# Transposing the parameters inside the first matmul unit, and writing the bias table behind the first up phase

## The chip, the core and the metric

The kernel runs on one core of one Trainium2 chip. The metric is the device time of one execution in microseconds (us); of several runs the median is given.

## What is computed

Two blocks run one after the other on 512 tokens of width 1024, all in float32. The first block has two layers of feed-forward, mixer, feed-forward; the second is a scan mixer with a mixture of experts. The change touches only the start of the first block: the first feed-forward and what prepares the mixer behind it.

```python
D_MODEL, SEQ, DEPTH, D_FF = 1024, 512, 2, 2816

def _swiglu(x, wg, wu, wd):
    return (jax.nn.silu(x @ wg) * (x @ wu)) @ wd

def first_block(x, rel_bias, ...):
    band_bias, valid = _band_bias_and_mask(rel_bias, x.shape[1])
    for l in range(DEPTH):
        h = 0.5 * _swiglu(x, ffn_w_gate[l, 0], ffn_w_up[l, 0], ffn_w_down[l, 0])
        x = _layernorm(ALPHA * x + h, ln_g[l, 0], ln_b[l, 0])
        h = _mixer(x, ..., band_bias, valid)
        x = _layernorm(ALPHA * x + h, ln_g[l, 1], ln_b[l, 1])
        h = 0.5 * _swiglu(x, ffn_w_gate[l, 1], ffn_w_up[l, 1], ffn_w_down[l, 1])
        x = _layernorm(ALPHA * x + h, ln_g[l, 2], ln_b[l, 2])
    return x
```

`band_bias` holds, for 8 heads, the bias of 128 queries against 256 keys. It depends only on the distance of query and key, so one row of 128 values a head, shifted by one place from query to query, gives all of it. Attention in the mixer is its only reader.

## The kernel before, in words

**Queues.** Each engine runs its own hand-written program in order: TensorE (PE), VectorE (DVE), ScalarE (ACT), GpSimd (POOL) and SyncE (SP), which issues nearly all loads. Engines wait for each other on counted semaphores. A wait holds everything behind it on that engine.

**Start.** SP loads x and the weights of the first two pairs of units into a ring of four slots. ACT and POOL issue some 30 small loads of parameter rows into `rows`. PE transposes x (L458, 32 transposes) and ACT copies the result into `xT`. Then PE waits for `rows_in` and `more_rows` (L461, L462), transposes the parameter rows (L464 to L468, 6 transposes into PSUM bank 4), waits for `oh_in` and makes the table's row of 8 x 128 values with one matmul (L471, bank 5). DVE, meanwhile, makes the sums of the first weights (`first_sums(0, 0)`, L1120 to L1125) and of x (`x_sums`, L1043 to L1047, four times), then waits for `par_tr`, copies the parameters out (L1446, L1448), copies the table's row into `erow` (L1452), frees bank set 1, makes the sums of the second unit (`first_sums(0, 1)`), runs a chain of some 30 tiny steps on the decay parameter (`lam`, L1460 to L1483, with one Exp on ACT, L854, in it), and enters the first feed-forward.

**The bias table.** `erow` is 8 partitions of 384 values. ACT writes it 128 times over into a DRAM scratch of 8 x 128 x 384 values (L856, semaphore `e_out`); SP reads it back with a row step of 383 values, which makes the shift, into `band` (L303, semaphore `band_in`). Before the change `erow` lies in a region that `collect_first` for the second unit overwrites, so DVE waits there for `e_out` (L1163). The read-back stands ahead of SP's last pair of up loads. DVE waits for `band_in` at the head of the first mixer (L1382).

**A feed-forward.** The up phase has 11 pairs of units (one unit for the gate, one for the up weights, two slots of the ring). The first pair runs as two units of 28 matmuls of 256 columns (`up_unit`, L554: four steps k of seven matmuls, of which the last four of each step wait for `xs_ready`). DVE takes each of them apart with `collect_first`. From the second pair on a pair is a `fine_unit`: four groups of 14 matmuls of 128 columns (L568) and three of 8 matmuls of 256 columns (L577), with waits for DVE's sums (`sums_ready`, `finer_ready`) and for ACT's copies out of PSUM (`snap_done`). ACT's fourth copy waits for `mult_done`, which DVE gives in `gated` (L1248) behind its sums of the next pair's weights (`coarse_first`, L1190). SP loads a unit's weights when the unit four places before it is done.

The down phase has 16 units of 21 or 14 matmuls (L554). In it lie six chunks of another product, `ada` (the modulation of the second block): SP loads 1 MB (`ada_load`, L262), PE multiplies (`ada_chunk`, L527, behind down units 1, 2, 4, 6, 8 and 10, each waiting for its own load by `ada_in`), ACT copies out (L939), and SP sends the result with four tiny DMAs (L268). SP's order around it is: weights of unit 4, second `ada` load, sends of the first chunk, weights of units 5 and 6, third `ada` load. ACT's last step of the up phase is the Silu of pair 10 (`silu(UP - 1)`, L902).

The recorded matmuls are passes: a float32 matmul shows as two of them, a transpose as one.

Of the kernel before, what the change touches and what calls it, by code (L numbers as in the profile page):

```python
# [13 lines left out]
def first_block_program(nc, d, mem):  # L14
# [10 lines left out]
    L, KT, FT, T = 2, 8, 22, 512  # L25
# [4 lines left out]
    with ctx:  # L30
# [3 lines left out]
        def place(*shape):  # L34
            size = int(np.prod(shape))
            v = arena[:, cursor[0]:cursor[0] + size]
            cursor[0] += size
            assert cursor[0] <= mem["size"], cursor[0]
            if len(shape) == 2:
                return v.rearrange("p (a b) -> p a b", b=shape[1])  # L40
            if len(shape) == 3:
                return v.rearrange("p (a b c) -> p a b c", b=shape[1], c=shape[2])
            return v
# [55 lines left out]
        rows = prob[0].rearrange("p a b -> p (a b)")[:, 0:768].rearrange("p (a b) -> p a b", b=128)  # L99
        onehot = prob[1].rearrange("p a b -> p (a b)")[:, 0:WIN]  # L100
        relb = prob[1].rearrange("p a b -> p (a b)")[:, WIN:WIN + HEADS]
        erow = place(3 * WIN)
        prob += [arena[:, wsum_at:wsum_at + HEADS * 2 * WIN].rearrange("p (a b) -> p a b", b=2 * WIN),
                 place(HEADS, 2 * WIN)]

# [146 lines left out]
        def _(sp):  # L252
# [11 lines left out]
            def ada_send(a):  # L264

                sp.wait_ge(ada_out, a + 1)
                for g in range(4):
                    sp.dma_start(ada_rows[2 * a:2 * a + 2, g, :], ada_part[32 * g:32 * g + 2, :])\  # L268
                      .then_inc(ada_rows_in, 16)
# [16 lines left out]
            def ffn_loads(f):  # L286
                l, s, at = f // 2, f % 2, ffn_at(f)

                def pair(i, g, slot, waits):
                    up_load(l, s, "ffn_w_gate", i, g, slot % SLOTS, waits)  # L290
                    up_load(l, s, "ffn_w_up", i, g + 1, (slot + 1) % SLOTS, waits)

                if f == 0:
                    first_loads()
                else:
                    pair(0, at, at, True)
                    pair(1, at + 2, at + 2, True)
                with sp.Fori(1, UP // 2) as i:
                    for p in range(2):
                        pair(i * 2 + p, i * 4 + (at + 2 * p), at + 2 * p, True)  # L300
                if f == 0:
                    sp.wait_ge(e_out, 16)
                    sp.dma_start(band, bass.AP(scratch.tensor, scratch.offset + WIN - 1,  # L303
                                               [[3 * WIN - 1, 128], [128 * 3 * WIN, HEADS], [1, 2 * WIN]]))\
                      .then_inc(band_in, 16)
                pair(UP - 1, at + 2 * UP - 2, at + 2 * UP - 2, True)
                for u in range(DOWN):
                    g = at + 2 * UP + u
                    q, (k0, n) = u // 4, PARTS[u % 4]
                    sp.wait_ge(unit_done, g - SLOTS + 1)  # L310
                    to = w_blocks(g % SLOTS, n).rearrange("p d k f c -> p d k (f c)")
                    for half in range(2):
                        r = (half * HK + k0) * 128
                        sp.dma_start(to[:, half, :, :],
                                     tiles(d["ffn_w_down"][l, s, r:r + n * 128, q * 256:q * 256 + 256]))\
                          .then_inc(w_ready[g % SLOTS], 16)
                    if u == 2:
                        ada_load(6 * f)
                    if u >= 4 and u % 2 == 0:
                        a = 6 * f + (u - 4) // 2  # L320
                        if a % 6 < 5:
                            ada_load(a + 1)
                        ada_send(a)

            for l in range(L):
                ffn_loads(2 * l)
# [123 lines left out]
        def _(pe):  # L450
# [3 lines left out]
            for j, k in enumerate(NORM_ORDER):  # L454
# [3 lines left out]
                    mm = pe.transpose(bank(6 + j % 2)[:, t * 128:(t + 1) * 128],  # L458
                                      x_tok[:, t, k * 128:(k + 1) * 128], ident)
                mm.then_inc(x_tr, 1)  # L460
            pe.wait_ge(rows_in, 16 * 11)  # L461
            pe.wait_ge(more_rows, 16 * (11 * (L - 1) + 9))  # L462
            for l in range(L):
                pe.transpose(psum[:, 4, l * 132:l * 132 + 70], rows[0:70, 2 * l, :], ident[0:70, 0:70])  # L464
                mm = pe.transpose(psum[:, 4, l * 132 + 70:l * 132 + 132], rows[0:62, 2 * l + 1, :],
                                  ident[0:62, 0:62])
            pe.transpose(psum[:, 4, 264:376], rows[0:112, 4, :], ident[0:112, 0:112])
            mm = pe.transpose(psum[:, 4, 376:424], rows[0:48, 5, :], ident[0:48, 0:48])  # L468
            mm.then_inc(par_tr, 1)
            pe.wait_ge(oh_in, 32)  # L470
            pe.matmul(psum[0:HEADS, 5, 0:WIN], relb[0:32, :], onehot[0:32, :], start=True, stop=True)\  # L471
              .then_inc(e_mm, 1)

            def keep_clock(b, n):

# [67 lines left out]
            def products(b0, wv, sv, k, right, first, last, sums_of=None, only=None):  # L543

                left = ((0, 0, wv[:, 0, k, 0, :], B11), (0, HT, wv[:, 1, k, 0, :], B21),
                        (3, 0, sv[:, 2, k, :], B22), (1, 0, sv[:, 1, k, :], T2),
                        (1, HT, wv[:, 1, k, 1, :], T4), (2, 0, sv[:, 0, k, :], T1),
                        (2, HT, wv[:, 0, k, 1, :], T3))
                for i, (b, c, w, x) in enumerate(left):
                    if only is not None and (x in RAW) != only:  # L550
                        continue
                    if i == 3 and sums_of is not None:
                        pe.wait_ge(xs_ready, sums_of)
                    mm = pe.matmul(psum[:, b0 + b, c:c + HT], w, right(x), start=(first and c == 0),  # L554
                                   stop=last, skip_group_check=True)
                return mm
# [63 lines left out]
            def up_unit(f, m, slot, k_waits):  # L620

                b0 = set_at(f, m)
                wv, sv = w_blocks(slot, 4), w_sums(m, 4)
                for k in range(4):
                    if k_waits:
                        pe.wait_ge(x_ready, (0, 16, 24, 40)[f] + 2 * k + 2)
                    right = {B11: xT[:, k, 0:HT], B21: xT[:, k + 4, 0:HT], B22: xT[:, k + 4, HT:],
                             T1: x_sum[:, 0, k, 0, :], T3: x_sum[:, 0, k, 1, :],
                             T2: x_sum[:, 1, k, 0, :], T4: x_sum[:, 1, k, 1, :]}
                    mm = products(b0, wv, sv, k, right.get, k == 0, k == 3, f * 4 + k + 1 if k_waits else None)  # L630
                mm.then_inc(unit_done, 1)

            def ffn(f):
# [189 lines left out]
        def _(act):  # L823
# [23 lines left out]
            for j, k in enumerate(NORM_ORDER):  # L847
# [4 lines left out]
                           params2[:, 0:16].rearrange("p (w k) -> p w k", w=2), ACT.Silu).then_inc(silu_ok, 1)  # L852
            act.wait_ge(y_in, 1)
            act.activation(lam_y, lam_y, ACT.Exp).then_inc(y_exp, 1)  # L854
            act.wait_ge(e_ok, 1)
            act.dma_start(scratch, erow[0:HEADS, :].unsqueeze(1).to_broadcast([HEADS, 128, 3 * WIN]))\  # L856
               .then_inc(e_out, 16)
            act.wait_ge(consts, 1)

            def early_squares(n):  # L860
# [21 lines left out]
            def ffn(f):  # L882
# [23 lines left out]
                for i in range(1, UP):  # L906
# [18 lines left out]
                    act.wait_ge(unit_done, at + 2 * i + 2)  # L925
                    snapshot(up, b0)
                silu(UP - 1)
                n = f // 2 * 3 + f % 2 * 2
                act.activation(junk, eps_ln, ACT.Sqrt)
                for q in range(4):  # L930
# [106 lines left out]
        def _(dve):  # L1037
# [108 lines left out]
            def collect_first(f, m):  # L1146

                b0 = set_at(f, m)
                ps = psum[:, b0:b0 + 4, :].rearrange("p b (h t) -> p (b h) t", h=2)
                base = snaps_at + 2 * m * 896  # L1150

                def two(at, step):
                    return arena[:, base + at:base + at + 2 * step].rearrange("p (a b) -> p a b", b=step)[:, :, 0:HT]

                def one(at):
                    return words(base + at, HT)

                def twice(at):
                    return one(at).unsqueeze(1).to_broadcast([128, 2, HT])

                dve.wait_ge(first_ready, f * 6 + m + 1)
                if f == 0 and m:
                    dve.wait_ge(e_out, 16)  # L1163
                dve.tensor_tensor(two(0, T), twice(T), ps[:, 1:3, :], ALU.add)
                dve.drain()
                dve.tensor_tensor(two(896, HT), twice(T), ps[:, 4:6, :], ALU.add)
                dve.drain()
                dve.tensor_tensor(one(896), one(896), ps[:, 6, :], ALU.add)
                dve.tensor_tensor(two(HT, 896), twice(896 + HT), ps[:, 3:5, :], ALU.add).then_inc(set_free[m], 1)
# [272 lines left out]
            first_sums(0, 0)  # L1442
            for k in range(4):
                x_sums(k, 2 * k + 2)
            dve.wait_ge(par_tr, 1)
            dve.tensor_copy(params2, psum[:, 4, 264:424]).then_inc(par2_ok, 1)  # L1446
            pv = params.rearrange("p (l c) -> p l c", c=CL)
# [4 lines left out]
            dve.tensor_copy(erow[0:HEADS, WIN:2 * WIN], psum[0:HEADS, 5, 0:WIN]).then_inc(e_ok, 1)  # L1452
            dve.drain()
            dve.sem_inc(set_free[1], 1)
            first_sums(0, 1)


            lam = pv[:, :, LAM:LAM + 2]
# [1711 lines left out]
```

## Time and profile before

| | |
|---|---|
| three runs | 3353.89 us median (3352.18 to 3355.06) |
| profiled execution | 3353.14 us, of which the span is 3351.4 us |
| PE busy | 3213.3 us (96%) |
| DVE, ACT, POOL busy | 54%, 21%, 5% |
| mean granted TensorE clock | 0.99 |
| DMA moved | 460.79 MB, 137 GB/s over the span |

PE is busy nearly all the time, so what counts is where it stands idle or runs at the lower of its two clocks (1.2 instead of 2.4 GHz, shown as 0.50). "Idle before" is the time that the engine did nothing ahead of a row, and the name behind the arrow is what ended it. Times in the timeline count from the start of the span; a merged row gives its first start, its length and how many instructions it holds.

### The profile page before, as it was taken

To read this page: it belongs to the slowest core of one execution; us is meant where nothing else is said; L and a number is where in the kernel's file an instruction comes from. 1 tells how busy PE (TensorE), PEld (TensorE's weight loads), DVE (VectorE), ACT (ScalarE), POOL (GpSimd) and SP (SyncE) were. 2 spreads that over 40 slices of the span, in tenths; PEclk is the share of its full clock that TensorE was granted. 3 is DMA by queue.
4 is the path that set the end of the run, shared out by engine and by line. 5 is a ranking of instruction groups with operands and counts; after the bars stand their busy time and mean duration, and the time that the engine had idled before them with its cause. 6 is when DMAs were issued, how large, how long until landed. Compare 5 with 4: busy or idle time off the path is not lost. (4 is left out here: it accounts for less than half of the span.)

```text
span 3351.4 us, 41174 instructions
## 1 busy us (share of the span) xinstructions
PE 3213.3 (96%) x16777; PEld 2328.2 (69%) x16777; DVE 1809.0 (54%) x2499; ACT 701.7 (21%) x1149; POOL 161.0 (5%) x159
## 2 busy tenths in 40 slices
PE   7999998999999999999999999899999999999997
PEld 6998844599987999864489987555865887333332
DVE  5776357477746777338387753524347655322122
ACT  1221015122101222013222200532564001100001
POOL 1000001000000000001000000100230000000000
PEclk9999999999999999999999999999999999999999
DMA  6333321333342332412323241322112235899998
GB/s 144 92 101 118 111 62 39 83 93 89 94 143 79 89 99 84 150 56 60 82 69 95 83 141 55 96 75 76 56 40 88 88 126 202 322 421 421 421 421 332
DMA packets 422016, 460.79 MB, mean 137 GB/s; under 512 B 33722, under 2 KB 393645, under 8 KB 397004
## 3 DMA queue, kind: packets, MB, share of 16 engines
q1 hardware_dynamic: 418592, 452.23, 40.3%
q10 hardware_dynamic: 1452, 1.67, 0.5%
q0 software_dynamic: 1792, 4.35, 0.3%
q8 instruction: 131, 2.15, 0.3%
q14 instruction: 49, 0.40, 0.0%
HBM read 450.12 MB, written 7.86 MB: 137 GB/s over the span
## 5 line engine op out<-in xcount | busy, mean ns | idle before, releaser
L554 PE MATMUL psum<-arena 128*128 128x256 f32 x2912 | 642.7, 381 | 7.3 <-DVE arena L1047 6.8
L554 PEld LDWEIGHTS psum<-arena 128*128 128x128 f32 x2912 | 548.8, 190 | 102.0 <-issue 14.4
L568 PEld LDWEIGHTS psum<-arena 128*128 128x128 f32 x4480 | 520.8, 192 | 15.8 <-issue 5.0
L568 PE MATMUL psum<-arena 128*128 128x128 f32 x4480 | 522.2, 275 | 8.5 <-ACT arena L891 8.5
L577 PE MATMUL psum<-arena 128*128 128x256 f32 x1920 | 434.3, 379 | 0.0
L577 PEld LDWEIGHTS psum<-arena 128*128 128x128 f32 x1920 | 355.2, 190 | 44.3
L2834 PE MATMUL psum<-arena 128*64 128x512 f32 x1536 | 347.0, 598 | 27.2 <-DMA arena<-in_w_gate_dram 13.9
L2834 PEld LDWEIGHTS psum<-arena 128*64 128x64 f32 x1536 | 112.6, 136 | 251.2 <-issue 248.6
L891 ACT COPY arena<-psum 128x896 f32<-128x896 f32 x160 | 145.2, 907 | 611.1 <-PE psum L568 601.3
L2064 PE MATMUL psum<-arena 128*128 128x256 f32 x1120 | 244.8, 380 | 2.3 <-DVE arena L2490 1.4
L2064 PEld LDWEIGHTS psum<-arena 128*128 128x128 f32 x1120 | 212.9, 190 | 34.3 <-DVE arena L2490 1.8
L742 PE MATMUL psum<-arena 128*128 128x512 f32 x416 | 187.2, 604 | 9.1 <-DVE arena L1390 6.3
L1120 DVE TENSOR_TENSOR arena<-arena 128x384 f32<-128x384 f32 (+1 forms) x72 | 39.1, 543 | 253.3 <-PE psum L554 238.9
L742 PEld LDWEIGHTS psum<-arena 128*128 128x128 f32 x416 | 77.9, 192 | 109.0 <-issue 101.0
L1876 PE MATMUL psum<-arena 128*128 128x512 f32 x320 | 141.8, 595 | 1.7 <-ACT arena L2092 1.7
L1231 DVE TENSOR_TENSOR arena<-arena 128x1024 f32<-128x1024 f32 x40 | 49.0, 1226 | 169.8 <-ACT arena L891 169.8
L1843 PE MATMUL psum<-arena 128*128 128x256 f32 (+1 forms) x384 | 132.4, 504 | 7.9 <-ACT arena L2100 5.1
L3048 DVE TENSOR_TENSOR arena<-arena,psum 128x512 f32<-128x512 f32 x64 | 43.5, 686 | 150.8 <-PE psum L2844 150.7
L1843 PEld LDWEIGHTS psum<-arena 128*128 128x128 f32 x384 | 74.7, 197 | 62.8 <-issue 51.7
L760 PE MATMUL psum<-arena 128*128 128x512 f32 x256 | 111.6, 592 | 1.4 <-ACT arena L962 1.4
L1876 PEld LDWEIGHTS psum<-arena 128*128 128x128 f32 x320 | 59.5, 190 | 71.7 <-issue 70.6
L1370 DVE SCALAR_TENSOR_TENSOR arena<-arena 128x512 f32<-128x512 f32 x132 | 100.1, 800 | 5.3 <-issue 0.4
(454 smaller groups left out, 3347.4 us busy)
## 6 DMA issues: line engine op xcount, KB each, us to landing
arena<-in_w_gate_dram SPq DMA_DIRECT2D x64, 1024.0 KB, 26.5
arena<-in_w_up_dram SPq DMA_DIRECT2D x64, 1024.0 KB, 26.7
arena<-in_w_down_dram SPq DMA_DIRECT2D x64, 1024.0 KB, 27.6
arena<-in_ffn_w_gate_dram SPq DMA_DIRECT2D x88, 512.0 KB, 5.0
arena<-in_ffn_w_up_dram SPq DMA_DIRECT2D x88, 512.0 KB, 5.1
arena<-in_ffn_w_down_dram SPq DMA_DIRECT2D x96, 384.0 KB, 3.7
arena<-in_w_in_dram SPq DMA_DIRECT2D x144, 256.0 KB, 3.2
arena<-in_ada_w_dram SPq DMA_DIRECT2D x24, 1024.0 KB, 7.3
```

What stands on the lines that cost most here:

```text
L554: mm = pe.matmul(psum[:, b0 + b, c:c + HT], w, right(x), start=(first and c == 0), stop=last, skip_group_check=True)
L568: mm = pe.matmul(psum[:, b0 + n // 4, n % 4 * 128:n % 4 * 128 + 128], left, right, start=(first and k == 0 and n % 4 == 0), stop=False, sk ...
L577: mm = pe.matmul(psum[:, b, f2 * HT:f2 * HT + HT], w[:, f2, k, :], x(k), start=(first and f2 == 0 and k == 0), stop=False, skip_group_chec ...
L742: mm = pe.matmul(bank(mix_bank(n)), w[:, k, :], xT[:, k, :], start=(j == 0), stop=(j == KT - 1))
L760: mm = pe.matmul(bank(side), ring[g % SLOTS][:, k * 128:(k + 1) * 128], yT[:, k, :], start=(k == 0), stop=(k == KT - 1))
L891: act.copy(snaps[:, to, :], psum[:, b0:b0 + 2, :].rearrange("p b c -> p (b c)")[:, 0:896])\
L1231: dve.tensor_tensor(v[:, :, 0:2, :], wide(4), v[:, :, 0:2, :], ALU.add)
L1370: last = dve.scalar_tensor_tensor(out=out[:, t, :], in0=src, scalar=col(w + 2 * c + t), in1=out[:, t, :], op0=ALU.mult, op1=ALU.add)
L1843: mm = pe.matmul(psum[:, side, 0:width], ring[side][:, k * 128:(k + 1) * 128], x[:, k, :], start=(k == 0), stop=(k == KT - 1))
L1876: mm = pe.matmul(bank(side), ring[side][:, k * 128:(k + 1) * 128], x[:, k, :], start=(k == 0), stop=(k == KT - 1))
L2064: mm = pe.matmul(psum[:, b0 + b, c:c + HT], w, right[xb], start=(k == 0 and c == 0), stop=(k == 3), skip_group_check=True)
L2834: mm = pe.matmul(psum[64 * e:64 * e + 64, bank0 + half, :], x[:, k, 64 * e:64 * e + 64], ring[(n + e) % SLOTS][:, r, half * 512:(half + 1) ...
```

## The change

1. PE: the waits for the parameter rows, the six transposes and the table's matmul become a function `parameters()`, which is called inside the first up unit, behind its third step k.
2. DVE: `first_sums(0, 1)` now stands ahead of the wait for `par_tr`.
3. `erow` lies in the first 384 words of `band`; a place of the old size stays reserved, so that all regions behind it keep their addresses. DVE's wait for `e_out` in `collect_first` is gone.
4. ACT: the write of the table moves from ahead of the first feed-forward to behind the Silu of pair 10 of the first up phase.
5. SP: the wait for `e_out` and the read-back move from ahead of the last up pair to behind the last down weights of the first feed-forward.

```diff
@@ region of erow @@
-        erow = place(3 * WIN)
+        erow = band.rearrange("p a b -> p (a b)")[:, 0:3 * WIN]
+        place(3 * WIN)
@@ SP, ffn_loads(f) @@
                         pair(i * 2 + p, i * 4 + (at + 2 * p), at + 2 * p, True)
-                if f == 0:
-                    sp.wait_ge(e_out, 16)
-                    sp.dma_start(band, bass.AP(scratch.tensor, ...)).then_inc(band_in, 16)
                 pair(UP - 1, at + 2 * UP - 2, at + 2 * UP - 2, True)
                 for u in range(DOWN):
...
                         ada_send(a)
+                if f == 0:
+                    sp.wait_ge(e_out, 16)
+                    sp.dma_start(band, bass.AP(scratch.tensor, ...)).then_inc(band_in, 16)
@@ PE, behind the transposes of x @@
-            pe.wait_ge(rows_in, 16 * 11)
...
-              .then_inc(e_mm, 1)
+            def parameters():
+
+                pe.wait_ge(rows_in, 16 * 11)
...
+                  .then_inc(e_mm, 1)
@@ PE, up_unit @@
                     mm = products(b0, wv, sv, k, right.get, k == 0, k == 3, ...)
+                    if f == 0 and m == 0 and k == 2:
+                        parameters()
                 mm.then_inc(unit_done, 1)
@@ ACT, ahead of the first feed-forward @@
-            act.wait_ge(e_ok, 1)
-            act.dma_start(scratch, erow[0:HEADS, :].unsqueeze(1).to_broadcast([HEADS, 128, 3 * WIN]))\
-               .then_inc(e_out, 16)
@@ ACT, ffn(f) @@
                 silu(UP - 1)
+                if f == 0:
+                    act.wait_ge(e_ok, 1)
+                    act.dma_start(scratch, erow[0:HEADS, :].unsqueeze(1).to_broadcast([HEADS, 128, 3 * WIN]))\
+                       .then_inc(e_out, 16)
@@ DVE, collect_first(f, m) @@
                 dve.wait_ge(first_ready, f * 6 + m + 1)
-                if f == 0 and m:
-                    dve.wait_ge(e_out, 16)
@@ DVE, ahead of the first feed-forward @@
                 x_sums(k, 2 * k + 2)
+            first_sums(0, 1)
             dve.wait_ge(par_tr, 1)
...
             dve.sem_inc(set_free[1], 1)
-            first_sums(0, 1)
```

PE at the start of the program, first before and then with the change (where line numbers have moved: L554 is L558 there, L464 to L471 are L468 to L475):

```order
L458 MATMUL psum<-arena 128x128 x32
L464 MATMUL psum<-arena 128x70
L465 MATMUL psum<-arena 128x62
L464 MATMUL psum<-arena 128x70
L465 MATMUL psum<-arena 128x62
L467 MATMUL psum<-arena 128x112
L468 MATMUL psum<-arena 128x48
L471 MATMUL psum<-arena 8x128
L554 MATMUL psum<-arena 128x256 x56
```

```order
L459 MATMUL psum<-arena 128x128 x32
L558 MATMUL psum<-arena 128x256 x21
L468 MATMUL psum<-arena 128x70
L469 MATMUL psum<-arena 128x62
L468 MATMUL psum<-arena 128x70
L469 MATMUL psum<-arena 128x62
L471 MATMUL psum<-arena 128x112
L472 MATMUL psum<-arena 128x48
L475 MATMUL psum<-arena 8x128
L558 MATMUL psum<-arena 128x256 x35
```

Three quarters of the first unit (21 of its 28 matmuls) now stand ahead of the parameters.

ACT from the last Silu of the first up phase on, before and with the change (L939 is L946 there, L887 is L890):

```order
L902 ACTIVATE arena<-arena 128x2x512
L929 ACT_TABLE_LOAD
L929 ACTIVATE arena<-arena 128x1
L939 COPY arena<-psum 128x256 x2
L887 COPY arena<-psum 128x256
```

```order
L905 ACTIVATE arena<-arena 128x2x512
L933 DMA band_scratch<-arena 1024x1x384
L936 ACT_TABLE_LOAD
L936 ACTIVATE arena<-arena 128x1
L946 COPY arena<-psum 128x256 x2
L890 COPY arena<-psum 128x256
```

The write of the table, which stood ahead of the feed-forward's first copy, now opens ACT's part of the down phase.

## Rows read from the trace of the kernel before

**Rows 1.** The page, first lines: span, and busy time of each engine.

```profile
span 3351.4 us, 41174 instructions
PE 3213.3 (96%) x16777; PEld 2328.2 (69%) x16777; DVE 1809.0 (54%) x2499; ACT 701.7 (21%) x1149; POOL 161.0 (5%) x159
```

**Rows 2.** Timeline of the start: start, length, engine, line, operation, [idle before <- releaser].

```profile
17.10 0.69 DVE L1125 TENSOR_TENSOR arena<-arena 128x512 f32<-128x512 f32 x1
...
20.61 0.25 PE L464 MATMUL psum<-arena 70*128 70x70 f32 x1 [3.84 <-DMA arena<-in_conv_w_dram]
...
22.85 22.50 PE L554 MATMUL psum<-arena 128*128 128x256 f32 x92
...
24.11 0.32 DVE L1446 COPY arena<-psum 128x160 f32<-128x160 f32 x1
...
24.71 1.28 ACT L854 ACT_TABLE_LOAD   x1
...
28.41 0.80 ACTq L856 DMA_DIRECT2D band_scratch<-arena  x1
...
35.34 0.69 DVE L1179 TENSOR_TENSOR arena<-arena 128x512 f32<-128x512 f32 x1
```

**Rows 3.** The same timeline, 45 to 100 us and 255 to 330 us.

```profile
46.41 0.69 DVE L1219 TENSOR_TENSOR arena<-arena 128x512 f32<-128x512 f32 x1
...
49.72 0.37 ACT L887 COPY arena<-psum 128x256 f32<-128x256 f32 x1 [11.66 <-PE psum L554]
...
57.35 3.36 PE L568 MATMUL psum<-arena 128*128 128x128 f32 x28 [1.09 <-ACT arena L891]
...
63.08 0.69 DVE L1164 TENSOR_TENSOR arena<-arena,psum 128x512 f32<-128x512 f32 x1 [8.42 <-DMA band_scratch<-arena]
...
70.14 1.23 DVE L1190 TENSOR_TENSOR arena<-arena 128x1024 f32<-128x1024 f32 x1 [4.51 <-DMA arena<-in_ffn_w_up_dram]
...
74.86 8.14 PE L568 MATMUL psum<-arena 128*128 128x128 f32 x56 [4.10 <-ACT arena L891]
...
259.52 6.41 PE L568 MATMUL psum<-arena 128*128 128x128 f32 x56
```

**Rows 4.** DMA queues, 28 to 65 us: packets, MB, share of 16 engines.

```profile
q10 hardware_dynamic: 1032, 1.57, 39.7%
```

**Rows 5.** DMA issues of 37.5 to 38.2 and 38.2 to 39 us: count, KB, us to landing.

```profile
arena<-in_ffn_w_gate_dram SPq DMA_DIRECT2D x1, 512.0 KB, 8.7
```

```profile
arena<-in_ffn_w_gate_dram SPq DMA_DIRECT2D x1, 512.0 KB, 27.0
```

**Rows 6.** DMA queues, 49 to 51 us (the only queue that moved anything).

```profile
q10 hardware_dynamic: 64, 0.10, 45.9%
```

**Rows 7.** Stages: bounds, length, busy PE, PEld, DVE, ACT, POOL, clock, DMA share, GB/s.

```profile
20.00:30.00 10.00, 9.39 (x30) 7.07 (x31) 8.45 (x23) 1.72 (x3) 0.00 (x0) 0.66 0.57 136
56.00:58.00 2.00, 0.91 (x9) 0.75 (x8) 0.00 (x0) 0.91 (x1) 0.00 (x0) 1.00 0.50 62
300.00:400.00 100.00, 100.00 (x528) 83.29 (x527) 44.96 (x72) 5.91 (x12) 4.70 (x4) 1.00 0.41 134
```

**Rows 8.** Timeline of the first down phase, 255 to 330 us.

```profile
301.22 1.06 ACT L902 ACTIVATE arena<-arena 128x1024 f32<-128x1024 f32 x1 [14.60 <-DVE arena L1239]
...
305.24 0.37 SPq L262 DMA_DIRECT2D arena<-in_ada_w_dram  x1
...
314.37 1.07 PE L527 MATMUL psum<-arena 128*32 128x256 f32 x16
```

**Rows 9.** The read-back: its landing (issues of 218 to 219 us), and timeline, 330 to 460 us.

```profile
arena<-band_scratch SPq DMA_DIRECT2D x1, 1024.0 KB, 7.4
```

```profile
393.91 1.42 SPq L334 DMA_DIRECT2D arena<-in_lru_wa_dram  x2
...
455.82 0.11 DVE L1388 MEMSET arena<- 128x60 f32 x1 [9.97 <-ACT arena L982]
```

More of the change, by code:

```diff
@@ L300, in ffn_loads @@
                         pair(i * 2 + p, i * 4 + (at + 2 * p), at + 2 * p, True)
-                if f == 0:
-                    sp.wait_ge(e_out, 16)
-                    sp.dma_start(band, bass.AP(scratch.tensor, scratch.offset + WIN - 1,
-                                               [[3 * WIN - 1, 128], [128 * 3 * WIN, HEADS], [1, 2 * WIN]]))\
-                      .then_inc(band_in, 16)
                 pair(UP - 1, at + 2 * UP - 2, at + 2 * UP - 2, True)
@@ L323, in ffn_loads @@
                         ada_send(a)
+                if f == 0:
+                    sp.wait_ge(e_out, 16)
+                    sp.dma_start(band, bass.AP(scratch.tensor, scratch.offset + WIN - 1,
+                                               [[3 * WIN - 1, 128], [128 * 3 * WIN, HEADS], [1, 2 * WIN]]))\
+                      .then_inc(band_in, 16)
             for l in range(L):
@@ L460, in _ @@
                 mm.then_inc(x_tr, 1)
-            pe.wait_ge(rows_in, 16 * 11)
[L462 to L471, printed above, removed]
-              .then_inc(e_mm, 1)
+            def parameters():
+                pe.wait_ge(rows_in, 16 * 11)
+                pe.wait_ge(more_rows, 16 * (11 * (L - 1) + 9))
+                for l in range(L):
+                    pe.transpose(psum[:, 4, l * 132:l * 132 + 70], rows[0:70, 2 * l, :], ident[0:70, 0:70])
+                    mm = pe.transpose(psum[:, 4, l * 132 + 70:l * 132 + 132], rows[0:62, 2 * l + 1, :],
+                                      ident[0:62, 0:62])
+                pe.transpose(psum[:, 4, 264:376], rows[0:112, 4, :], ident[0:112, 0:112])
+                mm = pe.transpose(psum[:, 4, 376:424], rows[0:48, 5, :], ident[0:48, 0:48])
+                mm.then_inc(par_tr, 1)
+                pe.wait_ge(oh_in, 32)
+                pe.matmul(psum[0:HEADS, 5, 0:WIN], relb[0:32, :], onehot[0:32, :], start=True, stop=True)\
+                  .then_inc(e_mm, 1)
             def keep_clock(b, n):
```

## The prediction, made before the changed kernel was run

> **What bounds the kernel now.** The page comes first: PE is busy for 96% of the span [rows 1], so the change can only give what PE loses near its start, and can only cost what makes PE wait anew. The timeline shows both losses at the start. PE idles 3.84 us for the last parameter row and starts the first unit at 22.85, although the first weight sums are there at 17.79 (17.10 + 0.69) [rows 2]. Later DVE waits 8.42 us for the table's write, then 4.51 us for an up load; ACT's copy hangs on DVE, and PE idles 4.10 us at 74.86 and runs the next 56 passes in 8.14 us where the same 56 later take 6.41 [rows 3]. The DMA views tell how the write behaves, the timeline of the down phase what stands where the write goes. There PE is busy for 100 us of 100 [rows 7]: a wait set there is paid in full.
>
> **The start, step by step.** A unit of 28 matmuls takes 12.0 us (11.66 + 0.37) [rows 3], a step of seven 3.0. The first unit can start at 17.79. Its first four sum products wait until about 19.4: four `x_sums` lie between 17.79 and 24.11 [rows 2], 1.6 each; that costs 0.3, and the later steps don't wait. Three steps end at 27.1. The parameter block took 2.24 us (20.61 to 22.85) [rows 2], mostly at the lower clock; at the upper I take half, so `par_tr` and `e_mm` come at about 28.1, and the second unit ends at 43.2 instead of 49.7.
>
> DVE has its four sums for the second unit (some 2.8 us of four times 0.69) done by then. What follows them and the copies, 24.11 to 35.34 less 2.8, is 8.4 us [rows 2]; the Exp's table load of 1.28 [rows 2] now lies in that chain rather than beside it, of which I let 0.5 show. So DVE enters the feed-forward at 37.0, **1.7 later** than before, although PE is 6 earlier. Its sums for the first fine group, ending at 47.1 (46.41 + 0.69) [rows 3], now end at 48.8 and become what PE waits for (about 2 us idle). That group takes 3.3, ACT's copy 1.09 as before [rows 3]; the second group starts at 53.2 instead of 57.35: **4.1 gained**. From there DVE has no wait for the write, and the next loads meet no write on the queues, so `gated` ends about 62.5, ahead of PE's need: the 4.10 us of idle time go, and the 1.73 us of lower clock behind it (8.14 - 6.41) [rows 3]. **Gain: 4.1 + 4.1 + 1.7 = 9.9 us.**
>
> Bounds: an idle stretch of 3.84 us was followed by 6.8 us at the lower clock (mean 0.66 over 10 us), one of 1.09 us by none [rows 7]. The new idle stretches, about 1.1 us ahead of the first unit and 2 ahead of the first fine group, are nearest to the latter and I price them at nothing; if both cost clock, 3.4 and 1.7 us go, and the gain is 4.8. If the Exp is hidden it is 10.4.
>
> **The write in its new place.** From its issue at 28.41 until DVE is released at 63.08 it takes **34.7 us** [rows 2, 3]. Its 1024 rows keep their DMA engines busy for 39.7% of 16 x 37 us, 0.23 us a row [rows 4]; at a share of 45.9% [rows 6] it fills about 7.3 engines, so eight engines with 128 rows each. That is 29.3 us of pure work, and no quieter place makes it shorter. What was issued behind it came late: of the gate weights issued at 38, the second half took 27.0 us to land, 65.4 in all [rows 5], and between 49 and 51 nothing but the write moved, at 45.9%, while those weights were outstanding [rows 6].
>
> Now ACT issues it at 302.28, when the last Silu ends (301.22 + 1.06). At 305.24 SP issues the second `ada` load, 1 MB, and at 314.37 PE begins the chunk that needs it [rows 8]. (These times are those of before; with the gain the whole stage lies 9.9 earlier, and the differences stay.) The load meets a write three microseconds old on eight of its 16 engines. If it lands with the write, at 302.3 + 34.7 = 337.0, PE stands still for **22.6 us**. Below, the write can't end before 302.3 + 29.3 = 331.6, a stall of 17.2; above, the gate load's tail of 36.9 us behind the write's issue (65.4 - 28.4 [rows 2, 5]) gives 24.8. Behind the stall PE restarts at the lower clock: 1.7 us by the case at 74.86 [rows 3], 3.4 by the one at 20.6 [rows 7], neither from so long an idle time; I take 2.5.
>
> Also stuck in SP's order behind that load are the four sends, the weights of units 5 and 6 and the third `ada` load. PE has units 3 and 4 to do after the stall, 35 matmuls or some 15 us at 12.0 us for 28; the gate load's rest landed within 3 us of the write's end, so I price these at nothing.
>
> **Edits priced at nothing.** ACT's 0.80 us of issue [rows 2] lie in its idle time before the first `ada` copy. The read-back leaves a stretch in which PE didn't wait. In its new place SP reaches it at about 393.9, where the mixer's loads began [rows 9]; the write has long landed, so the `e_out` wait holds nothing. It lands 7.4 us later, and DVE, which needs it at the mixer's head, is then idle until 455.82 for ACT [rows 9]. Without that cover it would cost up to 7.4. The place of `erow` in `band` and the kept reservation move no address behind them.
>
> **Sum:** -9.9 + 22.6 + 2.5 = +15.2 us. Against the profiled execution's own 3353.14 us (its span of 3351.4 and 1.7 around it) that is **3368.3**, forecast as 3368; the median of the runs lies 0.75 above that execution. The forecast's own range is +8.5 (gain 10.4, stall 17.2, clock 1.7) to +23.4 (4.8, 24.8, 3.4).
>
> **A rule against this reading.** The rows say that the write holds an engine against later loads: two microseconds in which it alone moved, with a load waiting [rows 6]. The Trainium skill, page "DMA: Bandwidth & Descriptors", section "Queues, rings and completion order", says that each engine takes turns between its queues, packet by packet. By that rule the `ada` load would share from its first packet; the sum it gives is the first rival's, and the rows so far speak against it.
>
> **Rivals.**
> *Even sharing.* The `ada` load's 1024 rows are 64 an engine; if each waits for one row of the write, that is 64 x 0.23 = 14.7 us, and with some 3 for the start and its own rows (an estimate from the 7.4 us in which 1 MB of 1 KB rows lands alone [rows 9]) it is there at about 322.8. The stall is 8.4, with 1.7 of clock: 8.4 + 1.7 - 9.9 = +0.2, 3353. For it: the gate load did get through eight engines at once. Against: rows 6.
> *The load slips past, and the kernel is faster.* The gate load's first half is shown as landed 8.7 us after issue, in the middle of the write [rows 5]. If the `ada` load did the same it would be there at 313.9, before 314.37, and the whole gain stays: -9.9, **3343**. The point that decides between faster and slower is a landing at about 322.6. Against: the halves share a semaphore, so that a landing may be counted from engines of both, and the second half shows 27.0.
> *A second wait.* The weights of unit 5 or the third `ada` load come late too, as the up load behind the gate load did (4.51 us at DVE [rows 3]), or the early first unit gives nothing: +20 to +25, up to 3378.
> *No effect at the start.* That the moved transposes don't let PE start early can be excluded: nothing else stands ahead of the first unit's wait.
>
> **How the numbers follow.** Forecast 0.70, even sharing 0.10, the load slips past 0.12, a second wait 0.08. The range of 3353 to 3376 holds the forecast's own and, barely, even sharing; what is left out is the faster case and the second wait, 2 in 10. About 0.2% (6.7 us) is what a measurement of this kernel can tell from no change: faster 0.12, same 0.10, slower 0.78.
>
> **What to look for.** At the start: first unit at about 17.8, no DVE wait for the write, no idle PE at 65 to 75. In the down phase: PE idle for about 22 us before the second `ada` chunk, released by that load, with the clock at 0.50 behind it, and only the write's queue moving, at a share of 0.45. The prediction is wrong if that chunk doesn't wait, or if PE's first fine group starts no earlier than before.

## The result, and the profile after

The changed kernel takes **3367.05 us** (median of 6 runs, 3365.14 to 3370.6); the kernel before, on the same chip, 3352.21 us (6 runs, 3349.29 to 3355.06). The ratio is 1.0045, with a 95% interval of 1.0032 to 1.0058: slower by 14.8 us. The forecast was 3368 us, or +15.2.

The page's first lines, which answer to [rows 1], show no engine busier than before. The span is 17.5 us longer, and PE's busy time 1.5 us less, so the loss is idle time. (This profiled execution, 3370.6 us, is the longest of the six.)

```profile
span 3368.9 us, 41173 instructions
PE 3211.8 (95%) x16777; PEld 2327.5 (69%) x16777; DVE 1809.1 (54%) x2499; ACT 701.3 (21%) x1149; POOL 161.0 (5%) x159
```

**What was gained.** The timeline of the changed kernel from 17 to 70 us answers to [rows 2, 3]. Line numbers have moved: L554 is L558 now, L568 is L572, L1125 is L1132, L1179 is L1184, L891 is L894.

```profile
17.45 0.69 DVE L1132 TENSOR_TENSOR arena<-arena 128x512 f32<-128x512 f32 x1
...
18.20 9.66 PE L558 MATMUL psum<-arena 128*128 128x256 f32 x42 [1.15 <-DVE arena L1132]
...
31.14 0.17 DVE L1468 TENSOR_SCALAR arena<-arena 128x4 f32<-128x4 f32 x1 [0.75 <-ACT arena L860]
...
37.86 0.69 DVE L1184 TENSOR_TENSOR arena<-arena 128x512 f32<-128x512 f32 x1
...
49.68 3.39 PE L572 MATMUL psum<-arena 128*128 128x128 f32 x28 [1.56 <-DVE arena L1224]
...
54.16 3.36 PE L572 MATMUL psum<-arena 128*128 128x128 f32 x28 [1.09 <-ACT arena L894]
...
57.09 0.68 DVE L1169 TENSOR_TENSOR arena<-arena,psum 128x512 f32<-128x512 f32 x1
...
67.39 6.41 PE L572 MATMUL psum<-arena 128*128 128x128 f32 x56
```

The first unit starts at 18.20 instead of 22.85; DVE's sum at 57.09 (L1169), which before waited 8.42 us for the write, waits for nothing; and the 56 passes that before began at 74.86 and took 8.14 us begin at 67.39 and take 6.41. They end at 73.80 instead of 83.00: **9.2 us gained**.

**What was lost.** The timeline of the down phase, with ACT's and SP's issues, answers to [rows 8]; behind it stands PE's list of waits from 280 to 400 us.

```profile
292.40 1.06 ACT L905 ACTIVATE arena<-arena 128x1024 f32<-128x1024 f32 x1 [14.98 <-DVE arena L1244]
292.41 0.80 ACTq L933 DMA_DIRECT2D band_scratch<-arena  x1
...
294.91 1.07 PE L531 MATMUL psum<-arena 128*32 128x256 f32 x16
...
295.92 9.33 PE L558 MATMUL psum<-arena 128*128 128x256 f32 x42
296.05 0.37 SPq L263 DMA_DIRECT2D arena<-in_ada_w_dram  x1
...
296.46 15.23 SPq L269 DMA_DIRECT2D arena<-arena  x4
...
311.74 14.66 SPq L310 DMA_DIRECT2D arena<-in_ffn_w_down_dram  x4
...
327.62 1.93 PE L531 MATMUL psum<-arena 128*32 128x256 f32 x16 [22.37 <-DMA arena<-in_ada_w_dram]
...
329.48 16.98 PE L558 MATMUL psum<-arena 128*128 128x256 f32 x70
...
346.39 1.07 PE L531 MATMUL psum<-arena 128*32 128x256 f32 x16
```

```profile
PE psum L531 <- DMA arena<-in_ada_w_dram: 22.4, 1, 22.4
```

PE stands still once, for **22.4 us**, ahead of the second `ada` chunk, and what ends the wait is the `ada` load that SP issued 3.6 us behind the write. The stages' table (columns as in [rows 7]) tells the price on the clock: granted at 1.00 while PE worked, 0.50 (the lower of its two levels) in the idle stretch, and still 0.50 at 330 to 332, when PE is busy again.

```profile
302.00:306.00 4.00, 3.25 (x16) 2.50 (x14) 3.51 (x6) 0.00 (x0) 0.00 (x0) 1.00 0.45 49
306.00:310.00 4.00, 0.00 (x0) 0.00 (x0) 1.50 (x3) 0.00 (x0) 0.00 (x0) 0.86 0.44 48
310.00:314.00 4.00, 0.00 (x0) 0.00 (x0) 0.00 (x0) 0.00 (x0) 0.00 (x0) 0.50 0.50 72
330.00:332.00 2.00, 2.00 (x6) 1.57 (x5) 0.00 (x0) 0.00 (x0) 0.00 (x0) 0.50 0.78 243
332.00:334.00 2.00, 2.00 (x9) 1.66 (x8) 0.00 (x0) 0.00 (x0) 0.00 (x0) 0.81 1.06 366
334.00:336.00 2.00, 2.00 (x11) 1.76 (x10) 0.00 (x0) 0.00 (x0) 0.00 (x0) 1.00 0.06 17
```

The third chunk stands at 346.39, and stood at 330.68 before: 15.7 later. Of that, 22.4 - 9.2 = 13.2 is the stall less the gain; the other 2.5 is the restart at the lower clock. In total this is +15.7, where the forecast had +15.2.

### The profile page after: what moved, and what is told of

It reads as the page before. It is cut to its first block and busy times, and to the rows that moved or that the text cites. A ratio compares the mean times of both kernels' runs of the same rounds, so it can differ in the third digit from the quotient of the medians.

```text
span 3368.9 us, 41173 instructions
## 1 busy us (share of the span) xinstructions
PE 3211.8 (95%) x16777; PEld 2327.5 (69%) x16777; DVE 1809.1 (54%) x2499; ACT 701.3 (21%) x1149; POOL 161.0 (5%) x159
## 5 line engine op out<-in xcount | busy, mean ns | idle before, releaser
L558 PE MATMUL psum<-arena 128*128 128x256 f32 x2912 | 642.5, 380 | 8.2 <-DVE arena L1054 6.5
L558 PEld LDWEIGHTS psum<-arena 128*128 128x128 f32 x2912 | 548.1, 189 | 103.4 <-issue 14.6
L572 PEld LDWEIGHTS psum<-arena 128*128 128x128 f32 x4480 | 519.2, 191 | 13.2 <-issue 5.0
L572 PE MATMUL psum<-arena 128*128 128x128 f32 x4480 | 520.6, 275 | 5.9 <-ACT arena L894 4.4
L894 ACT COPY arena<-psum 128x896 f32<-128x896 f32 x160 | 145.1, 907 | 607.0 <-PE psum L572 607.0
```

Of the source, the lines that this page charges most:

```text
L572: mm = pe.matmul(psum[:, b0 + n // 4, n % 4 * 128:n % 4 * 128 + 128], left, right, start=(first and k == 0 and n % 4 == 0), stop=False, sk ...
L894: act.copy(snaps[:, to, :], psum[:, b0:b0 + 2, :].rearrange("p b c -> p (b c)")[:, 0:896])\
```

## The experiments

The theory is that the start's 9.2 us are real, and that they are lost in one place: the `ada` load is held by the write on the eight engines that both use. The rivals: the loss comes from something else of the move (ACT's issue, the order of SP's queue), or the gain comes from the early first unit alone and the move of the write was needless. Eight kernels ran in two groups; the kernel before took 3352.38 us beside experiments 3 to 6 (median of 29 runs) and 3352.31 beside 1, 2, 7 and 8 (17 runs). Each diff is against the changed kernel, except where it says otherwise.

| kernel | write | first unit | median us | ratio to before, 95% |
|---|---|---|---|---|
| the change | behind Silu 10 | early | 3367.05 | 1.0032 to 1.0058 |
| start alone | old place | early | 3356.29 | 1.0004 to 1.0024 |
| move alone | behind Silu 10 | old | 3370.25 | 1.0034 to 1.0068 |
| small write | behind Silu 10, 8 rows | early | 3343.47 | 0.9965 to 0.9984 |
| old place | old place, no wait at DVE | early | 3351.38 | 0.9989 to 1.0008 |
| sixteen | behind Silu 10, 16 partitions | early | 3355.14 | 0.9998 to 1.0017 |
| sixteen, old place | old place, 16 partitions | early | 3342.14 | 0.9958 to 0.9981 |
| behind the load | behind the sends of the first `ada` chunk | early | 3366.09 | one run |
| pieces | eight pieces, up phase | early | 3343.01 | 0.9957 to 0.9979 |

**1. Start alone: is the early first unit worth anything by itself?** Against the kernel before, with points 1 and 2 of the change only.

```diff
@@ PE, up_unit @@
+                    if f == 0 and m == 0 and k == 2:
+                        parameters()
@@ DVE, ahead of the first feed-forward @@
                 x_sums(k, 2 * k + 2)
+            first_sums(0, 1)
             dve.wait_ge(par_tr, 1)
...
-            first_sums(0, 1)
```

> The kernel before with the start of the changed one alone: the parameters inside the first unit, DVE's second sums ahead of them; the write, its wait at DVE and the read-back stay where they were before. Theory A: the first unit starts at 18.2 instead of 22.85, but the write is issued 2 us later (30.5 instead of 28.4), so that what DVE waits for (the write, then the third pair's weights behind it) comes 2 to 3 us later too: PE restarts at about 76.4 instead of 74.9, and the kernel is as before within 3 us, like the run with the write at its old place. If the early start of PE were the gain, it would be 4 to 9 us faster.

Measured: 3356.29 us (10 runs, 3354.96 to 3360.52), ratio 1.0014 (1.0004 to 1.0024), 4.0 us slower. Its timeline:

```profile
18.42 9.66 PE L557 MATMUL psum<-arena 128*128 128x256 f32 x42 [1.87 <-DVE arena L1130]
...
30.66 0.80 ACTq L861 DMA_DIRECT2D band_scratch<-arena  x1
...
65.42 0.69 DVE L1169 TENSOR_TENSOR arena<-arena,psum 128x512 f32<-128x512 f32 x1 [8.01 <-DMA band_scratch<-arena]
...
76.53 8.93 PE L571 MATMUL psum<-arena 128*128 128x128 f32 x56 [8.74 <-ACT arena L896]
```

PE begins its first unit 4.4 us earlier, but the table now comes later and its write is issued at 30.66, 2.25 behind the old 28.41. The write's end is what bounds this stretch, so DVE is released 2.3 later (65.42 against 63.08), and the 56 passes end at 85.46 instead of 83.00. The early unit's time is turned into a longer wait (8.74 against 4.10). These 2.5 us, which are still there at the mixer's head (458.28 against 455.82), are all that the trace shows of the 4.0; the kernel was expected within 3 us of the one before.

**2. Move alone.** The changed kernel with points 1 and 2 undone.

```diff
@@ PE, up_unit @@
-                    if f == 0 and m == 0 and k == 2:
-                        parameters()
@@ DVE, ahead of the first feed-forward @@
                 x_sums(k, 2 * k + 2)
-            first_sums(0, 1)
             dve.wait_ge(par_tr, 1)
...
+            first_sums(0, 1)
```

> The changed kernel with the start of the one before (parameters ahead of the first unit, DVE's second sums behind them): the move of the write, the region in band, the missing DVE wait and the late read-back alone. Theory A: PE comes to its fourth fine group at 57.35 + 13.3 = 70.6 without a wait, 4.2 earlier than before, and saves 1.7 of lower clock: 5.9 gained; the down phase loses 22.4 of waiting and 2.5 of clock as in the changed kernel: 19 slower than before, about 3371. If the stall came from the new start, there would be none.

Measured: 3370.25 us (4 runs, 3367.61 to 3373.43), ratio 1.0051 (1.0034 to 1.0068). Its timeline at the start and in the down phase:

```profile
70.20 6.41 PE L569 MATMUL psum<-arena 128*128 128x128 f32 x56
```

```profile
297.72 1.07 PE L528 MATMUL psum<-arena 128*32 128x256 f32 x16
...
330.45 1.94 PE L528 MATMUL psum<-arena 128*32 128x256 f32 x16 [22.41 <-DMA arena<-in_ada_w_dram]
```

The 56 passes end at 76.61, so of the 9.2 us the write's leaving gives 83.00 - 76.61 = 6.4, and the early unit 76.61 - 73.80 = 2.8, and this only once the write is gone. (This trace's first unit starts at 22.36, 0.5 ahead of that in the kernel before, with nothing of the start changed; so the split is good to about half a microsecond.) The stall is the same to 0.1 us: it belongs to the move.

**3. Small write: is it the write's bulk?** One row a head instead of 128, read back with no step from partition to partition. This leaves out the shift of the bias from query to query, so the kernel serves for its time alone.

```diff
@@ SP, read-back @@
-                                               [[3 * WIN - 1, 128], [128 * 3 * WIN, HEADS], [1, 2 * WIN]]))\
+                                               [[0, 128], [128 * 3 * WIN, HEADS], [1, 2 * WIN]]))\
@@ ACT, write @@
-                    act.dma_start(scratch, erow[0:HEADS, :].unsqueeze(1).to_broadcast([HEADS, 128, 3 * WIN]))\
+                    act.dma_start(scratch[:, 0, :], erow[0:HEADS, :])\
```

> The changed kernel, with a write of one row per head (8 rows instead of 1024) at the new place, and a read-back that reads the same row for all 128 queries: this leaves out the shift of the bias from query to query. All waits and the size of the read-back stay. Theory A: the second ada load lands some 5 to 8 us after its issue, PE doesn't wait ahead of the second chunk, and the gain of the start is all that is left: 9.2 faster than before, about 3343. Theory B: the 22 us of waiting stay, about 3367.

Measured: 3343.47 us (10 runs, 3340.34 to 3350.56), ratio 0.9974 (0.9965 to 0.9984). The second chunk, in its timeline, has no wait:

```profile
305.38 1.07 PE L531 MATMUL psum<-arena 128*32 128x256 f32 x16
```

The order of every queue is that of the changed kernel, and only the write's rows are fewer. So the loss is those rows: 3367.05 - 3343.47 = 23.6 us, and what is left is a gain of 8.9. ACT's issue and SP's order are excluded.

**4. Old place: does the write at the start cost anything once DVE doesn't wait for it?** The write goes back ahead of the first feed-forward; the row in `band` and the late read-back stay.

```diff
@@ ACT, ahead of the first feed-forward @@
+            act.wait_ge(e_ok, 1)
+            act.dma_start(scratch, erow[0:HEADS, :].unsqueeze(1).to_broadcast([HEADS, 128, 3 * WIN]))\
+               .then_inc(e_out, 16)
@@ ACT, ffn(f) @@
-                if f == 0:
-                    act.wait_ge(e_ok, 1)
...
```

> The changed kernel with one part undone: ACT issues the table's write at its old place, ahead of the first feed-forward; the table's region in band, the missing DVE wait and the late read-back stay. Theory A (the write keeps eight of the sixteen DMA engines for some 34 us, and a load issued behind it lands only with its end): no stall in the down phase. The write is issued at about 31 instead of 28.4, ends at about 66, and the gate and up weights of the third pair, issued at about 32.7 and 44.7, land at 67 to 73 where DVE wants them at 59.6. PE then waits until about 78 at the place where it waited until 74.9 before: 3 us slower than before, about 3355. Theory B (what PE waited for in the down phase is late for SP's order or for the load itself, and later loads pass the write): 9 faster than before, 3343.

Measured: 3351.38 us (10 runs, 3349.59 to 3358.03), ratio 0.9998 (0.9989 to 1.0008). Its timeline:

```profile
44.74 20.24 SPq L279 DMA_DIRECT2D arena<-in_ffn_w_up_dram  x2
...
71.71 1.23 DVE L1194 TENSOR_TENSOR arena<-arena 128x1024 f32<-128x1024 f32 x1 [11.97 <-DMA arena<-in_ffn_w_up_dram]
...
76.42 7.93 PE L572 MATMUL psum<-arena 128*128 128x128 f32 x56 [8.77 <-ACT arena L897]
```

DVE's wait for the write is gone, and a wait of 11.97 us for up weights has taken its place. SP needed 20.24 us only to issue those loads while the write was on the queues. PE is no earlier than with the start alone (76.42 against 76.53). (This profiled execution, 3355.87 us, lies 4.5 above its kernel's median; what the others had less of isn't shown. On the interval the kernel is the one before.) So the removal of the wait in `collect_first` was not the point; the write must not lie ahead of loads that are soon needed.

**5 and 6. Sixteen partitions.** The table is laid on 16 partitions, and each writes 64 copies. First in the change's place, then in the old one. Both share the core of the edit:

```diff
@@ PE, parameters() @@
-                pe.matmul(psum[0:HEADS, 5, 0:WIN], relb[0:32, :], onehot[0:32, :], start=True, stop=True)\
+                pe.matmul(psum[0:2 * HEADS, 5, 0:WIN], relb[0:32, :], onehot[0:32, :], start=True, stop=True)\
@@ ACT, write @@
-                    act.dma_start(scratch, erow[0:HEADS, :].unsqueeze(1).to_broadcast([HEADS, 128, 3 * WIN]))\
+                    act.dma_start(scratch.rearrange("h (t c) w -> (h t) c w", t=2),
+                     erow[0:2 * HEADS, :].unsqueeze(1).to_broadcast([2 * HEADS, 64, 3 * WIN]))\
```

> The changed kernel, with the table's row made on 16 partitions (each head twice) and written from there, 64 copies each, so that the write has 16 DMA engines; place and bytes as in the changed kernel; the read-back comes in two halves. Theory A, with a cost of 0.23 us a row and engine: the write takes 64 x 0.23 = 14.7 us and a little; the second ada load lands at about 312, PE waits 7 to 8 us instead of 22.4 ahead of the second chunk, and with 1.7 of clock this cancels the gain of the start: 3352, as before. Theory C (the write is bound by what DRAM takes, 48 GB/s, whatever the engines): still 34 us and a wait of 22, about 3367.

> The write on 16 engines, at its old place ahead of the first feed-forward, with the changed start, the table's region in band and the late read-back. Theory A: the write runs from about 32 to 48, the third pair's weights land at about 50 to 53, ahead of DVE's need at 59.6; PE waits neither there nor in the down phase: 9 to 10 us faster than before, about 3343, and 24 faster than the changed kernel. Theory C: the write takes 34 us again and the kernel is some 3 us slower than before.

Measured in the change's place: 3355.14 us (10 runs, 3351.99 to 3360.83), ratio 1.0008 (0.9998 to 1.0017). The stages' table and the timeline of that kernel:

```profile
296.00:298.00 2.00, 2.00 (x10) 1.76 (x11) 1.91 (x2) 0.35 (x1) 0.00 (x0) 1.00 0.89 98
```

```profile
314.19 1.93 PE L533 MATMUL psum<-arena 128*32 128x256 f32 x16 [9.02 <-DMA arena<-in_ada_w_dram]
```

The write now fills 0.89 of the engines at 98 GB/s, where it filled 0.45 at 49, and is over in half the time; the stall shrinks from 22.4 to 9.0 us. That the loss follows the write's length is shown.

Measured in the old place: 3342.14 us (7 runs, 3340.45 to 3345.05), ratio 0.9970 (0.9958 to 0.9981). PE's waits from 50 to 420 us in that kernel, and its 56 passes:

```profile
PE psum L574 <- ACT arena L901: 1.1, 1, 1.1
```

```profile
67.12 6.41 PE L574 MATMUL psum<-arena 128*128 128x128 f32 x56
```

A write that ends by 48 us is out of the way of the weights of the second and third pair: the whole gain stays, and nothing waits in the down phase. This beats both kernels.

**7. Behind the load.** The write is issued when the sends of the first `ada` chunk have landed. SP issues these behind the second `ada` load, so that the write meets the third load instead of the second.

```diff
@@ ACT, ffn(f), ahead of the copy of ada chunk a @@
+                            if a == 1:
+                                act.wait_ge(ada_rows_in, 64)
+                                act.wait_ge(e_ok, 1)
+                                act.dma_start(scratch, ...).then_inc(e_out, 16)
```

> The changed kernel, with the write issued some 10 us later: on ACT behind the landing of the first chunk's sends, so that the second ada load is through and the third one is what meets the write. Theory A: no wait ahead of the second chunk; the third ada load, issued at about 306.5, lands with the write's end near 338 to 340, and PE waits some 17 us ahead of the third chunk, which it would reach at 321.5: 11 slower than before, about 3363. If it were the second load's own place in SP's order, the wait would stay ahead of the second chunk.

Measured: 3366.09 us (one run). Its timeline:

```profile
301.92 0.79 ACTq L942 DMA_DIRECT2D band_scratch<-arena  x1
...
305.10 1.07 PE L531 MATMUL psum<-arena 128*32 128x256 f32 x16
...
314.89 20.71 SPq L269 DMA_DIRECT2D arena<-arena  x4
...
339.18 1.94 PE L531 MATMUL psum<-arena 128*32 128x256 f32 x16 [17.70 <-DMA arena<-in_ada_w_dram]
```

The second chunk doesn't wait now, and the third does, 17.7 us. The stall goes with the `ada` load that is issued behind the write. (Down weights issued behind it, at 305 to 310, came late as well, but PE waited for none of them.)

**8. Pieces.** The write is cut into eight of 192 KB, one behind the Silu of each of the pairs 1 to 8.

```diff
@@ ACT, ffn(f), behind silu(i - 1) @@
+                    if f == 0 and 2 <= i < 10:
+                        c = 16 * (i - 2)
+                        act.wait_ge(e_ok, 1)
+                        act.dma_start(scratch[:, c:c + 16, :],
+                                      erow[0:HEADS, :].unsqueeze(1).to_broadcast([HEADS, 16, 3 * WIN]))\
+                           .then_inc(e_out, 16)
@@ SP, ahead of the read-back @@
-                    sp.wait_ge(e_out, 16)
+                    sp.wait_ge(e_out, 128)
```

> The changed kernel, with the write on eight engines cut into eight writes of 16 copies each, one behind each Silu of pairs 1 to 8 of the up phase; the read-back waits for all of them. Theory A: a piece keeps an engine for 16 x 0.23 = 3.7 us and holds a load behind it by no more than that, and the up weights have more slack than that: no wait anywhere, 9 to 10 us faster than before, about 3343. If the write cost its engines' time wherever it stands, PE would lose several us in each of the eight pairs.

Measured: 3343.01 us (8 runs, 3340.4 to 3344.06), ratio 0.9968 (0.9957 to 0.9979). The first piece's issue and the second and third `ada` chunk in its timeline:

```profile
80.12 0.29 ACTq L928 DMA_DIRECT2D band_scratch<-arena  x1
...
304.86 1.07 PE L531 MATMUL psum<-arena 128*32 128x256 f32 x16
...
321.17 1.07 PE L531 MATMUL psum<-arena 128*32 128x256 f32 x16
```

The same rows on the same eight engines cost nothing when no more than 16 lie on an engine at once. (The pieces lie in the up phase; the whole write at the head of that phase, in experiment 4, did cost.) Sixteen partitions in the old place and pieces can't be told apart in time; both are some 24 us faster than the change.

## Why the prediction was right, step by step

**The gain: 9.9 forecast, 9.2 measured.** Two terms of it were off, in opposite directions. The early unit was put at 4.1 and gave 3.2 where the prediction counted it, at the second fine group (57.35 - 54.16; 2.8 by experiment 2). The last weight sum ended at 18.14 instead of 17.79. DVE entered the feed-forward at 37.86, 2.5 later than before, where the prediction had 1.7 (the wait for the Exp showed as 0.75, where it let 0.5 show). The second fine group began at 54.16 instead of 53.2. The write's leaving was put at 4.1 + 1.7 = 5.8 and gave the other 6.0 (6.4 by experiment 2). The idle stretches priced at nothing did cost no clock: 1.15 us ahead of the first unit and 1.56 ahead of the first fine group, with the clock granted at 1.00 in every stretch from 16 to 24 and from 46 to 56. What the prediction didn't say is that the early unit is worth nothing without the move (experiment 1): it priced the edits as one sum, where one is the condition of the other.

**The stall: 22.6 forecast, 22.4 measured.** Place, releaser and size are right, and experiments 2, 3 and 5 show that it is the write's rows. The way to the number was only half right. One step was off without weight: the write is issued when the last Silu begins (292.41), not when it ends. That made the lead over PE's need 12.8 us instead of 12.1, while the load landed 35.1 us behind the write's issue instead of 34.7, and the two differences nearly cancel. The step that bears the number was that the load "lands with the write" because the write holds an engine against later loads. The queues' view of the changed kernel (packets, MB, share; q10 at this time is the write, q1 carries SP's loads) shows more. From 298 to 300 us:

```profile
q1 hardware_dynamic: 336, 0.34, 49.8%
q10 hardware_dynamic: 64, 0.10, 45.0%
```

From 304 to 306, where no other queue moved anything:

```profile
q10 hardware_dynamic: 63, 0.10, 44.3%
```

From 312 to 316:

```profile
q10 hardware_dynamic: 121, 0.19, 42.9%
q1 hardware_dynamic: 128, 0.13, 9.4%
```

On the eight free engines the load's half was through by 302. On the others nothing of it moved until 310 to 312, some 14 us behind its issue, and from then on it had one packet for each row of the write (a packet of these views is one row: 0.79 MB / 513, below, is 1.5 KB). So the forecast had the hold, and the rival of even sharing had what follows it. How many rows went first, the same view counts: from 290 to 296, which ends with the load's issue,

```profile
q10 hardware_dynamic: 72, 0.11, 16.2%
```

and from 290 to 310:

```profile
q10 hardware_dynamic: 513, 0.79, 35.9%
q1 hardware_dynamic: 520, 0.52, 8.1%
```

On each of the eight engines 9 rows had gone when the load was issued, and 64 when its turn came: some 55 went first, and of the 128 another 64 were left. The load had 64 on each engine too, so that, taking turns, the two ended together: the write's last rows went at 326 to 327, and the load landed at 327.55. The prediction hadn't counted them; that they were equal was luck. By these counts, with fewer rows of the load, or more of the write, the load would have landed ahead of the write's end; with more rows of the load, behind it. The rule of the Trainium skill, page "DMA: Bandwidth & Descriptors", section "Queues, rings and completion order", which the prediction set against its reading, is borne out by the rows of 312 to 316 as far as the taking of turns goes. That section of the Trainium skill lets an engine drain a packet of at most 64 descriptors before it turns to another queue; whether the 55 rows of the hold were part of one such packet is not shown.

**The clock: 2.5 forecast, 2.5 measured.** The term was a pick between 1.7 and 3.4, so that it hit to a tenth is luck. From the second chunk to the third the changed kernel takes 346.39 - 327.62 = 18.77 us, the kernel with pieces, which doesn't stall, 321.17 - 304.86 = 16.31.

**Priced at nothing, and it cost nothing:** the sends and down weights stuck behind the load (SP needed 15.23 and 14.66 us to issue them), ACT's issue, the read-back. PE's list of waits from 280 to 400 us has one entry, the stall. At the mixer's head DVE waits for ACT as it did before, and not for the read-back:

```profile
471.54 0.11 DVE L1393 MEMSET arena<- 128x60 f32 x1 [9.96 <-ACT arena L989]
```

**The rivals.** Even sharing (+0.2) fell to the 14 us of the hold. "The load slips past" fell: the load's landing is shown at 327.55, not before 314. A second wait didn't come. The sum, -9.2 + 22.4 + 2.5 = +15.7, stands beside +14.8 of the medians. The profiled pair differs by 17.5. At the mixer's head the difference is still 15.7 (471.54 against 455.82), so the other 1.8 arise behind it, at no one place that was found.

## What to carry to other kernels

A long write from few partitions doesn't disappear when the instruction that waits for it is moved: it slows the loads issued behind it, so look which load comes next and when its reader runs. Before it is moved, make it short or cut it up: here it took half the time on 16 partitions, and cost nothing in pieces of 16 rows an engine. And price edits in pairs as well as in a sum; here the early start alone was a loss, and a gain only with the write out of the way.

## What was not expected of the hardware

- **A load behind a queued write gets nothing at first, and then its turn.** The hold was some 14 us, in which 55 rows of the write went on each shared engine. In the kernel with sixteen partitions, with 64 rows on an engine in all, the load moved nothing from 296 to 304 us (below, the only queue that moved) and not until the write's end near 309.5; from 310 it ran at 368 GB/s.

```profile
q10 hardware_dynamic: 509, 0.78, 88.9%
```

```profile
310.00:312.00 2.00, 0.00 (x0) 0.00 (x0) 0.00 (x0) 0.00 (x0) 0.00 (x0) 0.50 1.06 368
```

  Whether the hold is a number of rows or of bytes is open.
- **The issuing engine is held as well.** SP's issue of four sends takes 2.4 us when no write is queued, and took 15.23 and 20.71 us behind one. The old-place kernel's 20.24 us for two loads of 512 KB is the same.
- **The partitions set the engines.** Eight partitions filled 0.45 of the 16, sixteen 0.89, at the same 0.23 us a row.
